# Sharing the first modulation products between VectorE and TensorE, and h(0) between ScalarE and VectorE, in an eight-core encoder step

## The chip, the cores and the metric

The kernel runs on the eight cores of one Trainium2 chip, as one program on all of them. Seven cores work on the prompt, the eighth on the sample. They don't exchange data. The time is the device time of the slowest core in microseconds (us). The engines of a core are named as in the profile: PE is TensorE's matrix product and PEld its weight load, DVE is VectorE, ACT is ScalarE, POOL is GpSimd, and SP issues the transfers.

## The reference

One layer of a streaming encoder trunk. What matters here is its beginning:

```python
mod = (jax.nn.silu(c) @ p["w_ada"][l] + p["b_ada"][l])[:, None, :]
sh1, sc1, g1, sh2, sc2, g2 = jnp.split(mod, 6, axis=-1)
h = rmsnorm(x, p["g_norm1"][l]) * (1.0 + sc1) + sh1
z = h @ p["w_in"][l]        # columns for latents, keys, values, queries, gates
...
x = x + g1 * mix            # mix: three kinds of attention, one output projection
h = rmsnorm(x, p["g_norm2"][l]) * (1.0 + sc2) + sh2
x = x + g2 * f              # f: gated feed-forward with a short convolution
```

All data are float32. D is 1024, so `w_ada` is 1024 x 6144, and the first two of its six column groups (shift and scale, 1024 columns each) stand ahead of the first normed input h.

## The kernel before, in words

Each core holds S = 1024 token slots, in two halves of CW = 512, with the model dimension on the partitions: x and h are KT = 8 tiles of 128 x 1024. In the names below the first digit of F and the argument of h is the half (F12 is half 1, weight tile 2).

**Modulation.** `w_ada` comes as 48 tiles n = 8 g + k of 128 x 1024 (512 KB each): group g (0 shift, 1 scale of the first norm), row block k. The stage `ada` (half a group, four tiles) lets DVE multiply a tile by the column silu_c[k] and add it to one tile of sums, `ada_acc`, in two instructions of 512 columns (L1197 for k = 0, L1200 for the others). When a group is done, PE adds up the 128 partitions: eight products with the sums as the stationary operand and one column of ones as the moving one, `MC0` for the shift, `MC1` and `MR1` for the two halves of the scale (L1576). DVE reads that bank and adds the bias (`write_mod`, stages `mod` and `h`). The sums of group 1 begin only when MC0 is filled, since both groups use the same tile. The first 14 tiles have places of their own (`ada_first`), the rest share two (`ada_raw`): tile n is loaded when tile n - 2 has been used. The places of `ada_first` lie where the split weights `weights_a` come later, so the first split of a weight chunk waits until all 16 tiles are used (L948).

**x.** ACT squares x, PE sums the squares over the partitions (XS0 for half 0: eight products of 512 columns with ones; L1545), ACT makes 1/rms, POOL multiplies half 0 of x by it (L899). The squares of half 1 are first added up by DVE (L1250), with one product XS1.

**h(0).** For each k DVE applies scale and shift (`normed`, L1222), ACT rounds the result to h_hi (L971), and h_lo = h - h_hi is subtracted by DVE for even k and POOL for odd k (`h_low_first`, L703). For h(1) DVE and ACT do it all (L1227, L974, L1238).

**First projections.** A weight chunk is split in the same way (ACT L950, DVE L1176), and each float32 product becomes three of rounded operands (`three`, L1537). F00 to F03 and F10 to F13 are banks of 8 x 3 products of 512 columns, F00 with F01 and then the others one after another, XS1 between F01 and F02, LN0 (squares of the latents) between F10 and F11. T1_t and T2_t follow per 128 tokens (L1611), with the small state products ST (L1624) and MC2 to MC4 between them. T1_1 uses the bank of F13, which DVE must have read (`f_out`, L1283).

**Order.** `plan_uses` gives the order of PE's work and the banks, `plan_stages` the order that ACT, DVE and POOL each go through. On each engine instructions run in the order written, and a wait stops all behind it. SP issues all loads in one order, `load_chunk` waiting for the place of the chunk before it. Chunks use three places in turn.

Of the kernel before, what the change touches and what calls it, by code (L numbers as in the profile page):

```python
# [20 lines left out]
F32 = mybir.dt.float32  # L21
# [46 lines left out]
ADA_FIRST = 14  # L68
M_SLOTS = 4
# [64 lines left out]
def plan_uses():  # L134
# [322 lines left out]
def build(nc, I, O):  # L457
    ctx = ExitStack()
    with ctx:
# [21 lines left out]
        eps = keep("eps", [1])  # L481
        skT = keep("stick_keys", [2, S])
# [34 lines left out]
        h_hi = s1("h_hi", [KT, S], F32R)  # L517
        h_own = s1("h_own", [KT, Q])
# [109 lines left out]
        s_acc = sem("ada_products_added")  # L628
        s_sq = sem("squares_written")
# [11 lines left out]
        s_hpool = sem("h_lo_written_by_pool")  # L641
# [56 lines left out]
        def h_low_first(eng, k, done):  # L698

            eng.wait_ge(s_hn, k + 1)  # L700
            eng.wait_ge(s_hhi, k + 1)
            cols = slice(0, CW)
            eng.tensor_tensor(h_lo[:, k, cols], xT[:, k, cols], h_hi[:, k, cols].bitcast(F32), ALU.subtract)\  # L703
                .then_inc(done, 1)

# [12 lines left out]
        h_count = KT  # L718
# [3 lines left out]
        def _(sp):  # L722
# [8 lines left out]
            def load_ada(n):  # L731
# [3 lines left out]
                if n >= ADA_FIRST + 2:  # L735
                    sp.wait_ge(s_acc, 2 * (n - 2) + 2)
# [23 lines left out]
            for i in range(3, 6):  # L760
                load_chunk(i)
# [50 lines left out]
        def _(pool):  # L812
# [18 lines left out]
            def rope_tile(t):  # L831
                wait_read(pool, f"T1_{t}", "A")
                z = zt[:, t % 2]
                if t == 0:
                    pool.wait_ge(s_cache, 112)
                    pool.wait_ge(s_h, h_count // 2 + h_count)
# [57 lines left out]
            for what, i in STAGES:  # L894
# [41 lines left out]
        def _(act):  # L936
            ch = Chain(act, s_chA)

            def split(i):
# [7 lines left out]
                else:  # L947
                    act.wait_ge(s_acc, 32)  # L948
# [49 lines left out]
            for what, i in STAGES:  # L998
# [168 lines left out]
        def _(dve):  # L1167
            ch = Chain(dve, s_chD)
            dve.memset(eps[:], EPS).then_inc(s_set, 1)
            dve.memset(ones, 1.0).then_inc(s_set, 1)  # L1170
# [8 lines left out]
            def ada(half):  # L1179

                g, at = divmod(half, 2)
                for k in range(4 * at, 4 * at + 4):
                    n = KT * g + k
                    if n < ADA_FIRST:
# [3 lines left out]
                    if k == 0 and g >= 1:  # L1188
                        wait_filled(dve, "MR1" if g == 2 else f"MC{g - 1}")
                        if g == 2:  # L1190
                            wait_filled(dve, "XS1")
                    for side in range(2):
                        cols = slice(512 * side, 512 * side + 512)
                        total = ada_acc[:, cols]
# [3 lines left out]
                        else:  # L1198
                            dve.wait_ge(s_acc, 2 * n + side - 1)
# [4 lines left out]
            def write_mod(n, g, a=0, b=KT):  # L1204
# [8 lines left out]
                if g in (1, 4):  # L1213
# [759 lines left out]
```

## Time and profile before

| | |
|---|---|
| median of three runs | 506.41 us (505.77 to 513.77) |
| span of the profiled execution (core 3, the slowest of eight) | 521.4 us |
| spans of the other cores in it | 490.8 to 518.0 us |
| PE busy | 461.2 us (88%) |
| DVE busy | 226.4 us (43%) |
| ACT busy | 136.3 us (26%) |
| POOL busy | 139.4 us (27%) |
| 16 DMA engines, instruction and data queues | 52.9% |

How to read it: a PE that is busy 88% of the time leaves little elsewhere, but the average hides the first 50 us, where it is mostly idle. Busy time says nothing of which wait ended last, so the stage is read from the order of time of each engine. "x16" is a count of instructions. PE needs two instructions for one float32 product of unrounded operands, one for a product of rounded ones. The granted clock is 1.0 at 2.4 GHz and 0.5 at 1.2 GHz.

### The profile page before, as it was taken

What the parts mean: (1) busy time and instruction counts of PE and PEld (TensorE: products, weight loads), DVE (VectorE), ACT (ScalarE), POOL (GpSimd) and SP (SyncE); (2) the same over time, 40 slices, a digit from 0 to 9 for tenths busy, and PEclk for the clock granted to TensorE, in tenths of its full rate; (3) what the DMA queues carried; (4) which work ended last, traced back from release to release, by engine and by line L of the source; (5) the groups of instructions that cost most, each with busy time, mean ns of one, the idle gap of its engine ahead of it and who ended that gap; (6) DMA issues with size and microseconds to landing.
All of it is one profiled execution on the core that took longest, in us unless ns stands there. A gap on an engine that the chain in (4) does not pass through costs nothing.

```text
span 521.4 us, 6909 instructions; the slowest of 8 cores (490.8 to 521.4 us)
## 1 busy us (share of the span) xinstructions
PE 461.2 (88%) x2766; PEld 415.7 (80%) x2766; DVE 226.4 (43%) x331; ACT 136.3 (26%) x236; POOL 139.4 (27%) x238
## 2 busy tenths in 40 slices
PE   0724899999899979999979999789999999999993
PEld 0224577888788879888757898779999999999992
DVE  0878896865562452573487957531000000000001
ACT  2302577210000021433775750121000000011001
POOL 0161200085645530103112200020454543350000
PEclk9955899999889998999989999987888888888887
DMA  8999445575664369744000000099998666663002
GB/s 235 336 342 311 131 141 152 177 229 181 192 196 127 107 205 319 207 134 162 1 2 0 1 1 1 0 299 334 343 349 295 228 211 193 198 186 113 0 1 46
DMA packets 27598, 87.16 MB, mean 167 GB/s; under 512 B 3120, under 2 KB 5040, under 8 KB 27568
## 3 DMA queue, kind: packets, MB, share of 16 engines
q1 hardware_dynamic: 27568, 86.74, 52.5%
q8 instruction: 22, 0.36, 0.3%
q14 instruction: 8, 0.07, 0.1%
HBM read 85.35 MB, written 1.38 MB: 166 GB/s over the span
## 4 chain that ended last, share of the span: by engine, by line
PE 61%; DVE 17%; DMA 12%; ACT 5%; issue 2%; SPq 1%; DVEq 0%; ACTq 0%
PE psum L1831 21%; PE psum L1529 13%; PE psum L1537 8%; DMA ada_raw<-in_ada 7%; PE psum L1611 5%; DVE ada_sums L1200 5%; DMA ada_first<-in_ada 4%; DVE ention_queries_and_gates L1440 3%; PE psum L1809 3%; PE psum L1791 2%; PE psum L1576 2%; DVE weights_a L1176 2%; PE psum L1750 1%; DMA raw_weights_b<-in_w 1%; PE psum L1762 1%
## 5 line engine op out<-in xcount | busy, mean ns | idle before, releaser
L1831 PE MATMUL psum<-h,raw_weights_c 128*128 128x147 f32 (+1 forms) x512 | 79.6, 329 | 1.8 <-ACT h L1143 1.8
L1831 PEld LDWEIGHTS psum<-h,raw_weights_c 128*128 128x128 f32 x512 | 79.2, 225 | 2.0 <-issue 2.0
L1611 PE MATMUL psum<-weights_a,h_hi 128*128 128x288 f32 (+1 forms) x256 | 68.1, 355 | 0.0
L1200 DVE SCALAR_TENSOR_TENSOR ada_sums<-ada_raw,silu_c,ada_sums 128x512 f32<-128x512 f32 x60 | 46.6, 821 | 32.4 <-DMA ada_raw<-in_ada 32.3
L1503 DVE TENSOR_TENSOR u<-psum,conv_sums 128x441 f32<-128x441 f32 (+1 forms) x8 | 4.6, 580 | 106.2 <-ACT conv_sums L1156 106.2
L1611 PEld LDWEIGHTS psum<-weights_a,h_hi 128*128 128x128 f32 x256 | 45.3, 193 | 5.5 <-issue 0.5
L1537 PE MATMUL psum<-h_hi,weights_a 128*128 128x512 f32 x128 | 44.1, 416 | 2.9 <-DVE h_lo L703 2.3
L1611 PE MATMUL psum<-weights_a,h_lo 128*128 128x288 f32 (+1 forms) x128 | 44.8, 350 | 0.0
L1529 PE MATMUL psum<-u,raw_weights_c 128*128 128x147 f32 x268 | 39.3, 317 | 0.0
L1529 PEld LDWEIGHTS psum<-u,raw_weights_c 128*128 128x128 f32 x268 | 39.1, 215 | 0.0
L1537 PEld LDWEIGHTS psum<-h_hi,weights_a 128*128 128x128 f32 x128 | 25.0, 195 | 12.4 <-DVE h_lo L703 2.8
L824 POOL TENSOR_TENSOR rope_cos_part<-rope_inputs,rope_slots 128x128 f32<-128x128 f32 (+1 forms) x32 | 14.1, 460 | 74.4 <-ACT rope_inputs L1046 46.0
L1576 PE MATMUL psum<-ones,ada_sums 128*128 128x1 f32 x96 | 15.4, 291 | 20.7 <-DVE ada_sums L1200 20.7
L1576 PEld LDWEIGHTS psum<-ones,ada_sums 128*128 128x128 f32 x96 | 15.3, 249 | 21.8 <-DVE ada_sums L1200 21.8
L923 POOL TENSOR_TENSOR residual_squares<-residual_squares 128x149 f32<-128x149 f32 (+1 forms) x12 | 5.5, 462 | 86.0 <-ACT residual_squares L1138 45.4
L1611 PEld LDWEIGHTS psum<-weights_a,h_lo 128*128 128x128 f32 x128 | 24.6, 192 | 2.8
L1537 PE MATMUL psum<-h_lo,weights_a 128*128 128x512 f32 x64 | 25.9, 404 | 0.0
L1545 PE MATMUL psum<-squares,ones 128*128 128x512 f32 x20 | 12.0, 746 | 12.5 <-ACT squares L964 12.5
L1762 PE MATMUL psum<-mla_queries,mla_keys 128*128 128x149 f32 x128 | 21.5, 308 | 1.1 <-DVE mla_probs L1431 0.8
L1507 DVE SCALAR_TENSOR_TENSOR residual<-psum,mod,residual 128x147 f32<-128x147 f32 x8 | 3.0, 371 | 44.2 <-PE psum L1529 44.2
L1762 PEld LDWEIGHTS psum<-mla_queries,mla_keys 128*128 128x128 f32 x128 | 18.2, 196 | 4.5 <-ACT mla_probs L1129 1.4
L873 POOL TENSOR_SCALAR ffn_a<-ffn_a,vectors 128x6 f32<-128x6 f32 (+1 forms) x8 | 2.5, 311 | 64.5 <-ACT ffn_a L1150 64.5
(228 smaller groups left out, 824.5 us busy)
## 6 DMA issues: line engine op xcount, KB each, us to landing
raw_weights_c<-in_w SPq DMA_DIRECT2D x47, 512.0 KB, 7.8
ada_raw<-in_ada SPq DMA_DIRECT2D x34, 512.0 KB, 4.3
raw_weights_a<-in_w SPq DMA_DIRECT2D x26, 512.0 KB, 9.1
raw_weights_b<-in_w SPq DMA_DIRECT2D x17, 512.0 KB, 7.8
ada_first<-in_ada SPq DMA_DIRECT2D x14, 512.0 KB, 18.1
x_slots<-in_x SPq DMA_DIRECT2D x2, 2048.0 KB, 16.6
raw_weights_a<-in_w SPq DMA_DIRECT2D x5, 384.0 KB, 3.6
raw_weights_c<-in_w SPq DMA_DIRECT2D x5, 384.0 KB, 3.9
```

The lines of the kernel that those rows point to most:

```text
L824: pool.tensor_tensor(a4[:, :, a], x4[:, :, a], cos.unsqueeze(1).broadcast_to([P, heads, half]), ALU.mult)
L1176: dve.tensor_tensor(lo[:, 0:n], raw_slots[RAW[i][0]][:, 0:n], hi[:, 0:n].bitcast(F32), ALU.subtract)\
L1200: ins = dve.scalar_tensor_tensor(out=total, in0=w, scalar=silu_c[:, k:k + 1], in1=total, op0=ALU.mult, op1=ALU.add)
L1440: dve.tensor_reduce(col_max[:, 0:hs].rearrange("p h q -> p (h q)"), probs[:, i % 2, :, 0:hs].rearrange("p t h q -> p (h q) t"), AX, ALU.max)\
L1529: ins = pe.matmul(out, raw_slots[RAW[i][0]][:, P * k:P * k + P], moving(k), start=(first and k == 0), stop=(last and k == n - 1))
L1537: ins = pe.matmul(out, w, a, start=(first and k == 0 and j == 0), stop=(last and k == len(pairs) - 1 and j == 2))
L1545: pe.matmul(out, ones, src, start=(k == 0), stop=(k == SUMMED[name] - 1)).then_inc(s_sums, 1)
L1576: ins = pe.matmul(out[:, j:j + 1], ada_acc[:, P * j:P * j + P], ones[:, 0:1], start=True, stop=True)
L1611: ins = pe.matmul(dst, x[:, k, cols], weights(part, k), start=(k == 0 and j == 0), stop=(k == KT - 1 and j == 2))
L1762: ins = pe.matmul(out[:, Q * j:Q * j + Q], kT[:, h, P * t:P * t + P], qT[:, h], start=True, stop=True)
L1809: ins = pe.matmul(out[:, 0:Q], w[:, P * k:P * k + P], mix[:, k], start=(fresh and k == 4), stop=(k == 3))
L1831: ins = pe.matmul(out[:, Q * j + at:Q * j + Q], w[:, P * k:P * k + P], hn[:, k, at:], start=(k == 0), stop=(k == KT - 1))
```

## The change

Tiles 5, 6 and 7 of groups 0 and 1 no longer go through DVE. PE multiplies them itself: each 128 x 128 block is a stationary operand with one column of silu_c as the moving one, added up in the banks MC0, MC1 and MR1 after the products that sum DVE's part. The banks are cleared first by a product with zeros, because blocks of columns are now accumulated over several products. Group 1 has sums of its own, `ada_acc1`. The split of chunk i waits for tiles 2i and 2i + 1 only. In h(0) ACT applies scale and shift for the odd k, DVE for the even ones, and DVE does all subtractions; chunk 1 is split in the middle of h(0). F00 and F01 (and F10 and F11) run by halves of the contraction: four k for the one bank, four for the other, and then the second four of each. XS1 follows F02, LN0 follows F11. Chunk 1 is loaded ahead of the second half of x, and chunk 3 ahead of the caches.

```diff
+ADA_BY_PE = (5, 6, 7)
+ADA_ACC = [n for n in range(48) if n >= 16 or n % KT not in ADA_BY_PE]
+ADA_PE = [n for n in range(16) if n % KT in ADA_BY_PE]
@@ plan_uses
-        if t == 1:
+        if t == 2:
             use("XS1", 6, "A")
-        if t == 0:
+        if t == 1:
             use("LN0", 4, "A")
@@ plan_stages
-    out = [("silu", 0), ("squares", 0), ("x_rstd", 0), ("ada", 0), ("ada", 1), ("mod", 0), ("ada", 2), ("ada", 3),
+    out = [("silu", 0), ("squares", 0), ("x_rstd", 0), ("ada", 0), ("ada", 1), ("ada", 2), ("mod", 0), ("ada", 3),
            ("split", 0), ("mod", 1), ("mod_rest", 1)]
-    out += [("h", 0), ("split", 1), ("squares", 1), ("split", 2), ("split", 3), ("x_rstd", 1), ("h", 1)]
+    out += [("h", 0), ("split", 2), ("squares", 1), ("split", 3), ("x_rstd", 1), ("h", 1)]
@@ SP
             load_chunk(0)
+            load_chunk(1)
             load_x(1)
-            load_chunk(1)
             load_chunk(2)
+            load_chunk(3)
@@ ACT
-                    act.wait_ge(s_acc, 32)
+                    for n in (2 * i, 2 * i + 1):
+                        ada_used(act, n)
+            def h_odd(k):
+                act.wait_ge(s_xr, k + 1)
+                act.wait_ge(s_scale, 1 + k // (KT // 2))
+                act.activation(xT[:, k, 0:CW], xT[:, k, 0:CW], ACT.Identity, bias=shift_ctx[:, k:k + 1],
+                               scale=scale1[:, k:k + 1]).then_inc(s_hnA, 1)
             def h_high(c):
                 for k in range(KT):
                     if c == 0:
+                        if k % 2 == 0:
+                            h_odd(k + 1)
+                            act.wait_ge(s_hn, k // 2 + 1)
+                        else:
+                            act.wait_ge(s_hnA, k // 2 + 1)
                         act.activation(h_hi[:, k, cols], xT[:, k, cols], ACT.Copy).then_inc(s_hhi, 1)
+                        if k == 3:
+                            split(1)
@@ DVE
                     n = KT * g + k
+                    if n in ADA_PE:
+                        continue
+                elif what == "h" and i == 0:
+                    for k in range(0, KT, 2):
+                        if k == KT // 2:
+                            write_mod("MR1", 1, KT // 2, KT)
+                        normed(0, k)
+                        if k:
+                            h_low(0, k - 2)
+                            h_low(0, k - 1)
+                        if k == KT // 2:
+                            split(1)
+                    h_low(0, KT - 2)
+                    h_low(0, KT - 1)
@@ POOL
-                elif what == "h" and i == 0:
-                    for k in range(1, KT, 2):
-                        h_low_first(pool, k, s_hpool)
@@ PE
+            def ada_block(n, js):
+                g, k = divmod(n, KT)
+                pe.wait_ge(s_ada1[n] if n < ADA_FIRST else s_ada[n % 2], 16)
+                w = ada_first[:, n] if n < ADA_FIRST else ada_raw[:, n % 2]
+                for j in js:
+                    ins = pe.matmul(mod_bank(g, j)[:, j:j + 1], w[:, P * j:P * j + P], silu_c[:, k:k + 1],
+                                    start=False, stop=(k == KT - 1 and j == js[-1]))
+                return ins
@@ PE, MC0 and MC1
+                    if name == "MR1":
+                        ada_block(KT + KT - 1, range(half, KT)).then_inc(s_full, 1)
+                        continue
+                    pe.wait_ge(s_acc, acc_done(g))
+                    if g < 2:
+                        for b in {0: ("MC0",), 1: ("MC1", "MR1")}[g]:
+                            pe.matmul(bank(b)[:, 0:KT], ones, zeros[:], start=True, stop=False)
+                    for j in range(KT):
+                        ins = pe.matmul(mod_bank(g, j)[:, j:j + 1], acc_of(KT * g)[:, P * j:P * j + P], ones[:, 0:1],
+                                        start=(g >= 2), stop=(g >= 2))
+                    if g < 2:
+                        for n in [n for n in ADA_PE if n // KT == g and n in PE_NO]:
+                            ada_block(n, range(KT)).then_inc(s_adape, 1)
+                        ins = ada_block(KT * g + KT - 1, range(half if g == 1 else KT))
@@ PE, F
+                    ts, half = ((0, 1) if t == 0 else (t,)), KT // 2
+                    for ks in ([range(half), range(half, KT)] if t == 0 else [range(KT)]):
+                        for tile in ts:
+                            for k in ks:
```

## Rows read from the trace of the kernel before

**Rows 1.** The page of core 3, part 2: the span in 40 slices of 13.0 us.

```profile
PE   0724899999899979999979999789999999999993
...
PEclk9955899999889998999989999987888888888887
```

**Rows 2.** The chain of waits, core 3: start us, us, what.

```profile
47.20 0.56 DVE x_slots L1222
...
54.60 0.69 DVE h_lo L703
...
67.72 16.66 PE psum L1537 x72
```

**Rows 3.** The timeline of DVE, core 3: start us, us, instruction, count, idle before and releaser.

```profile
13.30 0.88 DVE L1197 TENSOR_SCALAR ada_sums<-ada_first,silu_c 128x512 f32<-128x512 f32 x2 [9.62 <-DMA ada_first<-in_ada]
...
24.41 3.11 DVE L1200 SCALAR_TENSOR_TENSOR ada_sums<-ada_first,silu_c,ada_sums 128x512 f32<-128x512 f32 x2 [0.23 <-DMA ada_first<-in_ada]
31.19 0.17 DVE L1208 TENSOR_TENSOR mod<-psum,vectors 128x8 f32<-128x8 f32 x1 [3.66 <-PE psum L1576]
...
32.38 2.84 DVE L1197 TENSOR_SCALAR ada_sums<-ada_first,silu_c 128x512 f32<-128x512 f32 x2
35.14 6.70 DVE L1200 SCALAR_TENSOR_TENSOR ada_sums<-ada_first,silu_c,ada_sums 128x512 f32<-128x512 f32 x10
...
45.67 1.23 DVE L1176 TENSOR_TENSOR weights_a<-raw_weights_a,weights_a 128x1024 fp32r<-128x1024 f32 x1 [1.18 <-ACT weights_a L950]
46.81 0.15 DVE L1208 TENSOR_TENSOR mod<-psum,vectors 128x4 f32<-128x4 f32 x1
```

**Rows 4.** The timeline of POOL and ACT, core 3.

```profile
23.93 11.01 POOL L899 TENSOR_TENSOR x_slots<-x_slots,x_rstd 128x512 f32<-128x512 f32 x8 [23.50 <-ACT x_rstd L957]
...
56.75 1.15 ACT L971 ACTIVATE h_hi<-x_slots 128x512 fp32r<-128x512 f32 x2 [1.74 <-DVE x_slots L1222]
```

**Rows 5.** The timeline of PE, core 3, the first 70 us.

```profile
12.53 9.93 PE L1545 MATMUL psum<-squares,ones 128*128 128x512 f32 x16 [12.53 <-ACT squares L964]
...
44.54 3.58 PE L1576 MATMUL psum<-ones,ada_sums 128*128 128x1 f32 x16 [13.39 <-DVE ada_sums L1200]
...
66.44 1.12 PE L1545 MATMUL psum<-ada_sums,ones 128*128 128x512 f32 x2 [0.24 <-DVE ada_sums L1250]
```

**Rows 6.** Busy time by windows, core 3: PE, PEld, DVE, ACT, POOL, clock, DMA, GB/s.

```profile
49.30:55.00 5.70, 5.65 (x12) 3.56 (x12) 5.01 (x8) 2.29 (x4) 2.32 (x2) 0.50 0.99 308
139.60:140.60 1.00, 0.95 (x9) 0.95 (x9) 0.33 (x1) 0.00 (x0) 0.92 (x6) 0.99 0.14 53
140.60:147.20 6.60, 6.60 (x21) 5.54 (x22) 2.65 (x5) 0.00 (x0) 0.55 (x3) 0.50 0.60 174
```

**Rows 7.** The timeline of DVE, core 3, from h(1) on.

```profile
68.99 1.42 DVE L1227 SCALAR_TENSOR_TENSOR x_slots<-x_slots,scale,x_rstd 128x512 f32<-128x512 f32 x2 [0.19 <-ACT x_rstd L957]
...
80.13 0.75 DVE L1238 SCALAR_TENSOR_TENSOR h_lo<-x_slots,mod,h_hi 128x512 fp32r<-128x512 f32 x1 [0.51 <-ACT h_hi L974]
...
92.85 2.92 DVE L1200 SCALAR_TENSOR_TENSOR ada_sums<-ada_raw,silu_c,ada_sums 128x512 f32<-128x512 f32 x4 [4.11 <-DMA ada_raw<-in_ada]
...
103.08 0.68 DVE L1283 COPY stick_keys<-psum 128x512 f32<-128x512 f32 x1
...
112.66 3.67 DVE L1200 SCALAR_TENSOR_TENSOR ada_sums<-ada_raw,silu_c,ada_sums 128x512 f32<-128x512 f32 x4 [4.50 <-DMA ada_raw<-in_ada]
```

**Rows 8.** The timeline of PE, core 3, from T1_1 (104.61) on.

```profile
104.61 0.43 PE L1611 MATMUL psum<-weights_a,h_hi 128*128 128x288 f32 x2
...
117.33 1.84 PE L1576 MATMUL psum<-ones,ada_sums 128*128 128x1 f32 x16
...
139.65 2.77 PE L1576 MATMUL psum<-ones,ada_sums 128*128 128x1 f32 x16 [2.14 <-DVE ada_sums L1200]
```

**Rows 9.** The timeline of PE on two other cores: core 7, then core 0.

```profile
13.90 9.79 PE L1545 MATMUL psum<-squares,ones 128*128 128x512 f32 x16 [13.90 <-ACT squares L964]
...
107.46 0.50 PE L1611 MATMUL psum<-weights_a,h_hi 128*128 128x288 f32 x2 [1.20 <-DVE stick_keys L1283]
```

More of the change, by code:

```diff
@@ L68 @@
 ADA_FIRST = 14
+ADA_BY_PE = (5, 6, 7)
+ADA_ACC = [n for n in range(48) if n >= 16 or n % KT not in ADA_BY_PE]
+ACC_NO = {n: i for i, n in enumerate(ADA_ACC)}
+ADA_PE = [n for n in range(16) if n % KT in ADA_BY_PE]
+PE_NO = {n: i for i, n in enumerate(n for n in ADA_PE if n % KT != KT - 1)}
 M_SLOTS = 4
@@ L481, in build @@
         eps = keep("eps", [1])
+        zeros = keep("zeros", [KT])
         skT = keep("stick_keys", [2, S])
@@ L696, in wait_bank_free @@
                     wait_read(eng, before[0], by)
[L698 to L704, printed above, removed]
         class Chain:
@@ L717, in build, with ada_used, acc_done, acc_of @@
         own = slice(CTX, S)
-        h_count = KT
+        hn0 = KT // 2
+        def ada_used(eng, n):
+            if n in ACC_NO:
+                eng.wait_ge(s_acc, 2 * ACC_NO[n] + 2)
+            elif n in PE_NO:
+                eng.wait_ge(s_adape, PE_NO[n] + 1)
+            else:
+                wait_filled(eng, ("MC0", "MR1")[n // KT])
+        def acc_done(g):
+            return 2 * ACC_NO[max(n for n in ADA_ACC if n // KT == g)] + 2
+        def acc_of(n):
+            return (ada_acc1 if n // KT == 1 else ada_acc)[:]
         block = ctx.enter_context(nc.Block())
@@ L758, in _ @@
             sp.dma_start(rope_t[:].rearrange("p a n -> p (a n)"), I["rope"]).then_inc(s_cache, 16)
-            for i in range(3, 6):
+            for i in range(4, 6):
                 load_chunk(i)
@@ L1549, in chunk_tiles, with mod_bank @@
                 return hi.rearrange("p (k n) -> p k n", n=width), lo.rearrange("p (k n) -> p k n", n=width)
+            def mod_bank(g, j):
+                return bank("MR1") if g == 1 and j >= KT // 2 else bank(f"MC{g}")
+            def ada_block(n, js):
[6 more added lines that the diff above has]
+                return ins
             def own_tile(name, j):
@@ L1580, in _ @@
                     c, t = int(name[1]), int(name[2])
-                    wait_chunk(t)
-                    wait_bank_free(pe, name)
-                    hi, lo = chunk_tiles(t)
+                    if t == 1:
+                        continue
+                    ts, half = ((0, 1) if t == 0 else (t,)), KT // 2
                     cols = slice(CW * c, CW * c + CW)
-                    for k in range(KT):
-                        if t == 0:
-                            if c == 0:
-                                pe.wait_ge(s_hpool if k % 2 else s_h, k // 2 + 1)
-                            else:
-                                pe.wait_ge(s_h, h_count // 2 + k + 1)
-                        ins = three(out, [((hi[:, k], lo[:, k]), (h_hi[:, k, cols], h_lo[:, k, cols]))],
-                                    k == 0, k == KT - 1)
-                    ins.then_inc(s_full, 1)
+                    for ks in ([range(half), range(half, KT)] if t == 0 else [range(KT)]):
+                        for tile in ts:
+                            if ks[0] == 0:
+                                wait_chunk(tile)
+                                wait_bank_free(pe, f"F{c}{tile}")
+                            hi, lo = chunk_tiles(tile)
+                            for k in ks:
+                                if tile == 0:
+                                    pe.wait_ge(s_h, KT * c + k + 1)
+                                ins = three(bank(f"F{c}{tile}"),
+                                            [((hi[:, k], lo[:, k]), (h_hi[:, k, cols], h_lo[:, k, cols]))],
+                                            k == 0, k == KT - 1)
+                            if ks[-1] == KT - 1:
+                                ins.then_inc(s_full, 1)
                 elif name[:2] == "LN":
```

62 lines of the change are left out of this document (33 added, 29 removed).

## The prediction

> **What bounds the kernel now.** I read the views in this order. The page's 40 slices [rows 1] say where TensorE (PE) is not full: in the first five slices, and the granted clock is halved in two of them. From about 68 us on PE is busy almost without a gap, so time can be won or lost only ahead of that, or in how later waits move. The span profiled is 521.4 us on core 3; the median of the runs is 506.41 us. The profiled execution is the longer because its clock stays at 0.8 in the last ten slices, a stage that this change does not touch. I therefore work out a difference in the first 140 us of core 3 and add it to 506.4.
>
> What sets the end of the first stage is read from DVE's own order of time [rows 3], and the chain of waits runs through the same lines: the sums on VectorE (DVE) that multiply the modulation tiles (n = 0 to 15, eight for the shift, group 0, and eight for the scale, group 1), then PE's sixteen products of MC0, then again DVE to 44.5 us, and then the split of weight chunk 0. The time to watch is when DVE reads MC1, because h(0) starts there: 46.81 us [rows 3]. I call it T0. DVE had been stopped from 27.5 to 31.2 us, waiting for MC0.
>
> **The first stage, part by part.** Tiles land one each (24.41 - 13.30)/7 = 1.59 us: tile 0 at 13.3, tile 7 at 24.4, so tile 8 at 26.0, tile 12 at 32.3 and tile 15 at 37.1 [rows 3].
>
> What leaves DVE: tiles 5, 6, 7, 13, 14, 15. A tile costs it 6.70/5 = 1.34 us, but 3.11 us (tile 7) or 2.84 us (tile 8) while GpSimd scales x, 23.93 to 34.94 us [rows 3, 4]. That scaling stays. New DVE order: tile 8 from 26.0 to 28.8, tile 9 to 31.9, tile 10 to 35.0, tile 11 to 36.3, reading MC0 0.5, tile 12 to 38.2. DVE's sums are ready 6.3 us sooner than 44.5. The second sum tile is what lets it go on before MC0 is read.
>
> What PE gets: each tile is 8 products of float32, and the trace shows 8 such products as 16 instructions: 3.58 us for 16 at the low clock, 0.224 each [rows 5], and 1.84 us, 0.115 each, at the full one [rows 8]. MC0: the squares leave PE free at 12.53 + 9.93 = 22.46 us [rows 5]. Then 2 instructions that clear the bank, 16 that add up the lanes, 48 for three tiles. With the clock low from about 24.5 us, as it was in this trace, that is 17 at 0.115 and 49 at 0.224: full at 35.5 us, just ahead of DVE (36.3). All low: 37.3; all high: 30.1. MC1: 4 that clear two banks, 16 sums, 32 for tiles 13 and 14, 8 for half of tile 15: 60 instructions, none before 38.2 us. At 0.224 they take 13.4 us: T0 = 51.6. At 0.115, 6.9 us: 45.1.
>
> Everything thus hangs on PE's clock from 38.2 on. PE has idled since 35.5, and it starts low. What lifts it? In the stretch 49.3 to 55.0 us products of 512 columns ran at 0.50 and the clock was up at 55. From 44.54 us on PE was busy for 3.58 us with the one-column products of L1576, in a slice whose clock is 5 tenths, and the clock did not rise [rows 1, 5]. The best row is the later one: at 139.6 to 140.6 us PE is busy with L1576 and the clock falls to 0.50 in the middle of that burst, and it stays there to 147.2 although PE never pauses [rows 6]. So one-column products seem to count for little, and I take 0.224: T0 is 4.8 us later. The Trainium skill (TensorE: Matmul & The Clock Gate, part 1 on the clock gate) says that the lower clock is the default and that sustained activity of PE releases it; by that, a burst of 13 us would be released on its way, which is rival 1; the row at 140 us speaks against it.
>
> The split of chunk 0 costs nothing: chunk 0 follows the sixteen tiles, at about 38.7, ScalarE's part (1.18 of waiting on DVE) and DVE's 1.23 [rows 3] put its end at 41.1, under the MC1 burst. Without that cover it would cost up to 2.4. Before, it ended at 46.9 and was itself what MC1's read stood behind.
>
> **h(0), counted from T0.** ScalarE now does 12 operations (4 odd tiles, 8 roundings) at about 0.6 [rows 4] plus split(1), about 1.1: last h_hi at T0 + 8.7. DVE does 4 normed at 0.56, 8 subtractions at 0.69 [rows 2] and split(1) 1.23, with waits: h_lo 0 and 1 at + 2.3 and + 3.0, 2 and 3 at + 4.5 and + 5.2, chunk 1 at + 6.4, the last h_lo at + 9.8. PE starts F00 at + 2.3; the first half of tile 0, 12 products, is at low clock: 5.65 with its waits [rows 6], some 5.1 without, to + 7.4; then 12 products at 0.231 for each of the three remaining halves (16.66/72 [rows 2]): + 15.7. That is 3.7 sooner than before (PE fell idle 0.24 ahead of 66.44: T0 + 19.4 [rows 5]). F02 follows without a wait, to + 21.2. But XS1 now stands behind F02, so the second half's squares, which DVE has ready at + 16.6, are summed at + 21.2; before at T0 + 19.6. With full clock in F00 it would be + 20.2. So h(1) is 0.6 to 2.4, say 1.6 us later against T0.
>
> **What comes after.** From h(1) on the order on DVE is unchanged and tight: h(1) 68.99 to 80.88, splits, tiles 16 and 17, a wait of 4.11 for tile 18, whose load goes out only when tile 16 is used, then work without a gap to f_out(1,3), done at 103.76, and tile 22 at 112.66 [rows 7]. So 22.9 us pass from the end of h(1) to the read of F13, whatever PE does, and T1_1 needs that bank: core 0 shows it as a wait of 1.20 at 107.46 us [rows 9]. PE, ahead by now, ends F13 and T1_0 sooner: h(1)'s last tile, 0.7 for it, 2.8 for F11's last half, 11.1 for F12 and F13, 0.6 for LN0, 3.2 for T1_0 put it at 18.4, and it idles 4.5 us. A wait of 2.14 us ahead of 139.65 was enough for the clock to fall [rows 6, 8]; I expect low clock for about 5 us of T1_1 and T2_0, a loss of 2.5. PE reached MC2 at 117.33, 36.4 after h(1)'s end and 12.7 after T1_1's start [rows 8]; now 22.9 + 12.7 + 2.5 = 38.1, some 1.5 later (1 sooner if there is no low clock, 3.5 later if it lasts the 7 us of [rows 6]). DVE's tile 23 (116.3, at + 35.4) does not bind. From MC2 on both kernels are the same, stalls for tiles included.
>
> SP: chunk 3 waits for chunk 0's split (about 41 us), and behind it in SP's queue the caches, the tables and chunks 4 and 5, and then tiles 16 and 17, are due only with f_out(0,2) and ada(4), behind h(1) on DVE, beyond 80 us: no cost; if that cover were gone, what is late next is skT's sum. Chunk 1 ahead of x's second half: it is needed at T0 + 4. Moving GpSimd's four subtractions away frees nothing that is waited for.
>
> Sum: + 4.8 (MC1) + 1.6 (XS1 behind F02, low clock) + 1.5 (idle before T1_1) = + 7.9 us: 506.4 + 7.9 = 514.3. On core 3: 529.3.
>
> **Rivals.**
> 1. *The clock rises inside the burst of MC1.* For it: the clock does rise under products of 512 columns; against it: [rows 6]. After 5.7 us, as at 49.3: 25 instructions low, 35 high, 9.6 us, T0 = 47.8, + 1.0; F00 starts at full clock, + 0.6; T1_1 + 1.5. Total + 3.1: 509.5. Chance 0.17.
> 2. *PE's gain carries.* If the order on DVE has slack that I don't see (tile 18 landing sooner, say), the 3.7 us that PE gains on F00 and F01 stay, and with a high clock T0 is 45.1: - 1.7 - 3.7 = - 5.4: 501. Against it: the wait at 107.46 and DVE without gaps from 92.85 to 108. Chance 0.10, 0.05 of it beyond 2% faster.
> 3. *MC0 becomes the gate* (slower). MC0, the read of it, tile 12 and MC1 are one chain. On core 7 the squares end at 23.69 [rows 9]; all 66 instructions low put MC0 at 38.5, 2.2 us behind DVE's tile 11. It decides from MC0 later than 36.3 on. Total + 10.1 and more: 516.5 to 520. For it: 35.5 is only 0.8 short of it. Chance 0.18.
> 4. The forecast, 510 to 518: chance 0.55.
>
> **Numbers.** The ends: MC1 at 0.115 to 0.224, XS1 0.6 to 2.4, T1_1 - 1 to + 3.5, MC0 up to 2.2. The range 504 to 519 leaves out most of rival 2 and a tail above. Two per cent, about what can be told from no change, is 10.1 us: slower from 516.5, faster below 496.3. Slower: 0.14 of rival 3 and 0.12 of the forecast, 0.26. Faster 0.05. Within 2%: 0.69.
>
> **What would show it.** Right: DVE reads MC1 at 51 to 52 us, the clock at 0.50 from 38 to then; MC0's last product before 36.5; h(1) begins near 75.4; a wait of 3 to 5 us ahead of T1_1, with the clock low behind it; tile 22 near 119. Wrong: MC1 read before 48; XS1 earlier against MC1 than 19.6 us; no wait at T1_1. The surest way for me to be wrong is the clock in the burst.

## The result, and the profile after

The changed kernel takes 509.17 us (median of five runs, 508.43 to 532.02); the kernel before, now with five runs, 505.77 us. The ratio is 1.0095 with an interval of 1.0053 to 1.0136, so the change costs 4.8 us (0.95% of 505.8; by the interval 2.7 to 6.9). The forecast was + 7.9 us, and 514.3.

Single cores scatter by several us, so the times of landmarks are given as the mean of the eight cores of a profiled execution, read from each core's timeline of DVE and PE. The ratio leaves out executions in which pairs of cores ran at a lower mean clock (about 0.89 in place of 0.945), so it gives 4.8 us and not the 3.4 between the medians, and as most executions on the chips of the later experiments had such cores, I compare there the spans of cores of like clock.

| mean of eight cores, us | before | after | moved |
|---|---|---|---|
| DVE reads MC1 (T0) | 47.80 | 52.67 | + 4.9 |
| h(1) starts | 69.98 | 76.05 | + 6.1 |
| DVE reads F13 | 105.52 | 111.17 | + 5.6 |
| MC2 is full: DVE starts tile 24 | 121.31 | 128.88 | + 7.6 |
| DVE starts tile 32 | 144.19 | 151.08 | + 6.9 |
| PE idle between 85 and 135 us | 0.73 | 5.13 | + 4.4 |

First the page of the changed kernel (core 1, the slowest, span 506.6 us), in 40 slices of 12.7 us; it answers to [rows 1].

```profile
span 506.6 us, 7091 instructions; the slowest of 8 cores (500.9 to 506.6 us)
...
PE   0978999958999999799996999997899999999991
...
PEclk9955699998998999999999899999899999999996
```

PE is now nearly full in slices 2 to 4, where it partly idled before, and the clock is at half, or little above, in slices 3 to 5: the work was moved to PE and PE did most of it slowly. The 5 in slice 9 (101 to 114 us) is new: PE idles there.

The timeline of DVE on core 1, from the second group on (start, us, instruction, count, idle before and releaser), answers to [rows 3, 7].

```profile
26.40 1.89 DVE L1230 TENSOR_SCALAR ada_sums_second<-ada_first,silu_c 128x512 f32<-128x512 f32 x2 [4.99 <-DMA ada_first<-in_ada]
28.22 10.12 DVE L1233 SCALAR_TENSOR_TENSOR ada_sums_second<-ada_first,silu_c,ada_sums_second 128x512 f32<-128x512 f32 x6
38.26 0.15 DVE L1241 TENSOR_TENSOR mod<-psum,vectors 128x8 f32<-128x8 f32 x1
...
38.71 1.41 DVE L1233 SCALAR_TENSOR_TENSOR ada_sums_second<-ada_first,silu_c,ada_sums_second 128x512 f32<-128x512 f32 x2
40.04 1.22 DVE L1209 TENSOR_TENSOR weights_a<-raw_weights_a,weights_a 128x1024 fp32r<-128x1024 f32 x1
53.18 0.16 DVE L1241 TENSOR_TENSOR mod<-psum,vectors 128x4 f32<-128x4 f32 x1 [11.91 <-PE psum L1607]
...
59.85 2.62 DVE L1270 TENSOR_TENSOR h_lo<-x_slots,h_hi 128x512 fp32r<-128x512 f32 x4
...
76.87 1.42 DVE L1263 SCALAR_TENSOR_TENSOR x_slots<-x_slots,scale,x_rstd 128x512 f32<-128x512 f32 x2 [5.74 <-ACT x_rstd L975]
```

DVE has its part of group 1 ready at 40.1 us (38.71 + 1.41), some 4 us sooner than before, and MC0 no longer stops it: at 38.26 it reads MC0 without a wait. But then it stands idle for 11.91 us until PE has MC1. The split of chunk 0 (40.04) lies under that wait, as forecast. The last h_lo of h(0) is done at 62.5, 9.3 us after T0 (forecast 9.8).

PE on the same core answers to [rows 5]:

```profile
23.70 0.28 PE L1641 MATMUL psum<-zeros,ones 128*128 128x8 f32 x2
23.84 1.93 PE L1643 MATMUL psum<-ones,ada_sums 128*128 128x1 f32 x16
25.63 9.71 PE L1607 MATMUL psum<-silu_c,ada_first 128*128 128x1 f32 x48
40.18 1.02 PE L1641 MATMUL psum<-zeros,ones 128*128 128x8 f32 x4 [4.84 <-DVE ada_sums_second L1233]
41.05 3.55 PE L1643 MATMUL psum<-ones,ada_sums_second 128*128 128x1 f32 x16
44.47 3.55 PE L1607 MATMUL psum<-silu_c,ada_first 128*128 128x1 f32 x16
47.88 6.96 PE L1607 MATMUL psum<-silu_c,ada_raw 128*128 128x1 f32 x32
...
74.43 1.02 PE L1592 MATMUL psum<-ada_sums,ones 128*128 128x512 f32 x2
```

MC0 is full at 35.3 (forecast 35.5), 3 us ahead of DVE. MC1's burst starts at 40.18, and DVE can read the first half 13.0 us later (forecast 13.4). The sums of XS1 come at 74.43, which is T0 + 21.25 (forecast + 21.2).

The windows of the same core show the clock (length, PE busy, PEld, DVE, ACT, POOL, clock, DMA share, GB/s):

```profile
23.70:26.40 2.70, 2.70 (x26) 2.69 (x25) 0.00 (x0) 1.32 (x2) 1.07 (x1) 1.00 0.93 337
26.40:35.30 8.90, 8.90 (x43) 8.85 (x42) 8.90 (x7) 0.00 (x0) 8.90 (x7) 0.50 1.01 347
40.20:44.50 4.30, 4.30 (x21) 4.30 (x21) 1.06 (x1) 0.00 (x0) 0.00 (x0) 0.50 1.05 336
44.50:47.90 3.40, 3.40 (x18) 3.40 (x18) 0.00 (x0) 0.00 (x0) 0.00 (x0) 0.50 0.98 277
47.90:54.80 6.90, 6.90 (x33) 6.86 (x33) 1.33 (x4) 1.17 (x2) 0.00 (x0) 0.50 0.98 302
55.00:58.00 3.00, 2.17 (x5) 1.81 (x6) 2.93 (x7) 3.00 (x5) 0.00 (x0) 0.50 0.45 166
58.00:62.00 4.00, 4.00 (x14) 3.15 (x14) 3.96 (x7) 4.00 (x8) 0.00 (x0) 0.69 0.36 95
62.00:66.00 4.00, 4.00 (x19) 3.34 (x18) 3.02 (x5) 2.92 (x6) 0.00 (x0) 1.00 0.26 55
```

PE is busy without a gap from 40.2 to 54.8 and stays at 0.50, and it had fallen to 0.50 at 26.4 in the middle of the other burst. All eight cores show 0.50 between 40.5 and 52 us. On this core it comes back only at about 60.6, under F00's products of 512 columns.

Last, PE at T1_1, which answers to [rows 8, 9]:

```profile
115.38 0.82 PE L1688 MATMUL psum<-weights_a,h_hi 128*128 128x288 f32 x2 [7.68 <-DVE stick_keys L1330]
...
118.39 0.50 PE L1688 MATMUL psum<-weights_a,h_hi 128*128 128x288 f32 x2
```

Here PE waits 7.68 us for DVE to read F13, the bank that T1_1 needs; on the other cores it is 3.9 to 5.8, 5.1 on the mean of all (forecast 3 to 5). The first 3 us behind the wait run at the low clock on this core, 3 to 6 us on the others.

### The profile page after: what moved, and what is told of

The parts are those of the page before. It is cut to its first block, busy times and chain, and to the rows that moved or that the text cites. A ratio compares the mean times of both kernels' runs of the same rounds, so it can differ in the third digit from the quotient of the medians.

```text
span 506.6 us, 7091 instructions; the slowest of 8 cores (500.9 to 506.6 us)
## 1 busy us (share of the span) xinstructions
PE 451.9 (89%) x2868; PEld 408.6 (81%) x2868; DVE 218.5 (43%) x320; ACT 138.5 (27%) x240; POOL 138.9 (27%) x234
## 3 DMA queue, kind: packets, MB, share of 16 engines
q1 hardware_dynamic: 27568, 86.74, 54.8%
## 4 chain that ended last, share of the span: by engine, by line
PE 65%; DVE 14%; DMA 10%; ACT 5%; issue 2%; SPq 1%; DVEq 0%; ACTq 0%
PE psum L1908 18%; PE psum L1576 11%; PE psum L1688 10%; PE psum L1584 8%; DMA ada_raw<-in_ada 4%; DMA ada_first<-in_ada 4%; DVE ention_queries_and_gates L1487 4%; PE psum L1886 2%; DMA raw_weights_a<-in_w 2%; PE psum L1643 2%; PE psum L1868 2%; PE psum L1607 2%; DVE ada_sums_second L1233 2%; DVE ada_sums L1233 2%; PE psum L1827 1%
## 5 line engine op out<-in xcount | busy, mean ns | idle before, releaser
L1908 PE MATMUL psum<-h,raw_weights_c 128*128 128x147 f32 (+1 forms) x512 | 67.5, 293 | 1.8 <-ACT h L1175 1.8
L1908 PEld LDWEIGHTS psum<-h,raw_weights_c 128*128 128x128 f32 x512 | 66.7, 193 | 2.4 <-issue 2.0
L1233 DVE SCALAR_TENSOR_TENSOR ada_sums<-ada_raw,silu_c,ada_sums 128x512 f32<-128x512 f32 x56 | 44.5, 838 | 33.8 <-DMA ada_raw<-in_ada 33.8
L1584 PE MATMUL psum<-h_hi,weights_a 128*128 128x512 f32 x128 | 43.0, 412 | 1.4 <-DVE h_lo L1270 1.0
L1576 PE MATMUL psum<-u,raw_weights_c 128*128 128x147 f32 x268 | 34.0, 288 | 0.0
L1576 PEld LDWEIGHTS psum<-u,raw_weights_c 128*128 128x128 f32 x268 | 33.8, 189 | 0.0
L1592 PEld LDWEIGHTS psum<-squares,ones 128*128 128x128 f32 x20 | 4.4, 240 | 19.4 <-issue 15.7
L919 POOL TENSOR_TENSOR x_slots<-x_slots,x_rstd 128x512 f32<-128x512 f32 x8 | 12.5, 1591 | 24.9 <-ACT x_rstd L975 24.9
L968 ACT ACTIVATE weights_a<-raw_weights_a 128x1024 fp32r<-128x1024 f32 (+1 forms) x11 | 10.8, 1001 | 26.2 <-DMA raw_weights_a<-in_w 26.2
## 6 DMA issues: line engine op xcount, KB each, us to landing
raw_weights_c<-in_w SPq DMA_DIRECT2D x47, 512.0 KB, 12.7
```

The lines of the kernel that those rows point to most:

```text
L919: pool.tensor_tensor(xT[:, k, 0:CW], xT[:, k, 0:CW], rb[:, 0:CW], ALU.mult).then_inc(s_xr, 1)
L968: act.activation(hi[:, 0:n], raw_slots[slot][:, 0:n], ACT.Copy).then_inc(s_whi, 1)
L1233: ins = dve.scalar_tensor_tensor(out=total, in0=w, scalar=silu_c[:, k:k + 1], in1=total, op0=ALU.mult, op1=ALU.add)
L1576: ins = pe.matmul(out, raw_slots[RAW[i][0]][:, P * k:P * k + P], moving(k), start=(first and k == 0), stop=(last and k == n - 1))
L1584: ins = pe.matmul(out, w, a, start=(first and k == 0 and j == 0), stop=(last and k == len(pairs) - 1 and j == 2))
L1592: pe.matmul(out, ones, src, start=(k == 0), stop=(k == SUMMED[name] - 1)).then_inc(s_sums, 1)
```

## The experiments

**Theory.** The loss is made of MC1's burst on PE at the low clock (+ 4.8), of XS1 behind F02 (+ 1.6) and of PE's idle time ahead of T1_1 (+ 1.5). **Rivals:** one-column products are slow whatever the clock; the sums, the cleared banks or the halves cost the time, not PE's tiles; the early loss is made up for later.

### The burst: three, one or no tile on PE

The changed kernel itself, on the chip of the next three:

> The changed kernel again, as the yardstick for the others of this group. Both theories expect the same of it: 1.006 to 1.014 of the kernel before, DVE reading MC1 at 52.7 us (mean of the cores, 47.6 before) and using tile 24 at 129 (121.3 before).

T0 53.21, h(1) at 76.95, tile 24 at 130.43, PE idle between 85 and 135 us 5.56: the picture of the first profile again.

No tile on PE; VectorE adds up all sixteen, all else as changed:

```diff
-ADA_BY_PE = (5, 6, 7)
+ADA_BY_PE = ()
@@ PE, MC and MR: sixteen one-column products in all, no cleared bank
+                    for j in range(half, KT) if name == "MR1" else range(half if g == 1 else KT):
+                        ins = pe.matmul(out[:, j:j + 1], acc_of(KT * g)[:, P * j:P * j + P], ones[:, 0:1],
+                                        start=True, stop=True)
```

> The change with all sixteen tiles on VectorE and the rest of it kept (own sums for group 1, h(0) on ScalarE and VectorE, halves). Theory P (TensorE's burst at the low clock is the loss): MC1 read at 45.8 us on the mean of the cores, 7 earlier than in the change, tile 24 at 122, and the time 0.995 to 1.003 of before. Rival H (the loss is in the new order behind MC1: XS1 behind F02, the idle before T1_1): MC1 is read earlier, but tile 24 stays at 126 or later and the time at 1.006 or more.

One tile of each group on PE:

```diff
-ADA_BY_PE = (5, 6, 7)
+ADA_BY_PE = (7,)
```

> The change with only tiles 7 and 15 on TensorE. Theory P: each tile costs TensorE 3.6 us and saves VectorE 1.34, so the burst of MC1 is 32 instructions, 7.2 us, from 41.7 on: MC1 read at 48.0 to 49.2 us, between the change (52.7) and none (45.8), tile 24 at 124 to 125.5, the time 1.001 to 1.006. Rival H: tile 24 at 126 or later, as in the change.

| mean of eight cores, us | T0 | h(1) starts | tile 24 | spans of cores with clock 0.925 or more, against before (499.2) |
|---|---|---|---|---|
| three tiles (the change) | 53.21 | 76.95 | 130.43 | + 6.4 |
| one tile | 49.30 | 72.94 | 125.90 | + 2.4 |
| no tile | 47.53 | 71.07 | 123.50 | + 1.5 |

DVE and PE of the kernel with no tile on PE, core 1:

```profile
39.67 2.74 DVE L1233 SCALAR_TENSOR_TENSOR ada_sums_second<-ada_first,silu_c,ada_sums_second 128x512 f32<-128x512 f32 x4
42.32 2.74 DVE L1233 SCALAR_TENSOR_TENSOR ada_sums_second<-ada_raw,silu_c,ada_sums_second 128x512 f32<-128x512 f32 x4
47.02 0.16 DVE L1241 TENSOR_TENSOR mod<-psum,vectors 128x4 f32<-128x4 f32 x1 [0.82 <-PE psum L1635]
```

```profile
45.11 3.57 PE L1635 MATMUL psum<-ones,ada_sums_second 128*128 128x1 f32 x16 [11.00 <-DVE ada_sums_second L1233]
```

A tile costs DVE 1.37 us (2.74 for two) and PE 3.55. With the tiles gone, MC1 is read 5.7 us sooner and all that follows moves with it: h(1) by 5.9, tile 24 by 6.9. With one tile the gap of 5.7 is two thirds closed (3.9). So PE's tiles are the + 4.8, at 1.8 to 2 us each, the clearing products that they need (1.02 us at 40.18) included; the sums, the second sum tile and the halves cost T0 nothing on balance. T0 came 1.7 us later than I had expected of the kernel with no tile: tiles 5 to 10 run beside GpSimd's scaling of x (23.30 to 36.09 us on core 1), which I had priced too low. PE's idle time ahead of T1_1 stays at 4.9 us in this kernel, and h(1) starts 23.5 us after T0, as in the change: the second and the third term do not come from the burst.

### Is it the clock? Wide products between the one-column ones

Products of 512 columns are put ahead of each of PE's tiles and into its wait for DVE; nobody reads what they write.

```diff
@@ ada_block
+                for _ in range(2):
+                    pe.matmul(bank("F00"), ones, w[:, 0:512], start=True, stop=True)
                 for j in js:
@@ MC1, ahead of the wait for DVE's sums
+                    if g == 1:
+                        pe.wait_ge(s_ada1[13], 16)
+                        for _ in range(8):
+                            pe.matmul(bank("F00"), ones, ada_first[:, 13, 0:512], start=True, stop=True)
```

> The change with products added whose result nobody reads: two of 512 columns (float32, two instructions each) ahead of each modulation tile on TensorE, eight between MC0 and MC1. They only cost time, unless they lift the clock. Theory P with the clock as its cause: the granted clock is 1.0 in the burst of MC1 for most of it, which takes 10 to 12 us instead of 14.0 although it does more, and MC1 is read at 49 to 51 us. Rival W (the one-column product costs 0.224 us for another reason than the clock): the burst takes 17 us or more and MC1 is read after 56.

PE on core 1 in this kernel (timeline), then the windows of core 1, then of core 3:

```profile
35.20 7.13 PE L1640 MATMUL psum<-ada_first,ones 128*128 128x512 f32 x16
42.17 0.51 PE L1647 MATMUL psum<-zeros,ones 128*128 128x8 f32 x4
42.53 1.93 PE L1649 MATMUL psum<-ones,ada_sums_second 128*128 128x1 f32 x16
44.32 1.96 PE L1607 MATMUL psum<-ada_first,ones 128*128 128x512 f32 x4
46.12 1.84 PE L1609 MATMUL psum<-silu_c,ada_first 128*128 128x1 f32 x16
```

```profile
44.00:48.00 4.00, 4.00 (x26) 3.04 (x26) 0.00 (x0) 0.00 (x0) 0.00 (x0) 1.00 1.04 339
48.00:52.00 4.00, 4.00 (x22) 2.81 (x22) 0.00 (x0) 0.00 (x0) 0.00 (x0) 1.00 0.99 278
...
44.00:48.00 4.00, 4.00 (x21) 2.71 (x21) 0.00 (x0) 0.00 (x0) 0.00 (x0) 0.87 1.06 333
48.00:52.00 4.00, 4.00 (x18) 3.75 (x17) 0.00 (x0) 0.00 (x0) 0.00 (x0) 0.50 0.98 303
```

On core 1 the same sixteen one-column instructions take 1.84 us where they took 3.55 in the change. On core 3, after the clock had fallen, they take 3.41 in this very kernel. So the clock is their price, and not the number of columns or the load of the stationary block. PE was equally busy in both kernels; what differs is the width of what it multiplied. The clock stayed at 1.00 through the burst on five of the eight cores, dipped for a while on core 0, and fell to 0.50 and stayed there on cores 3 and 6, in the middle of a mixed burst, so the cure isn't sure. It doesn't pay either: T0 is 57.16 on the mean (54.7 on the five cores, 62.2 and 63.5 on cores 6 and 3), where I had expected 49 to 51. By the mean that is rival W's number (after 56), but not its mechanism, as the 1.84 shows. A float32 product of 512 columns is two instructions of 0.446 us (7.13/16) and I had counted half. The spans of the cores at the higher clock are 509.2 us, 3.6 above the change's. Without the fillers, sixty instructions at 0.115 would be 6.9 us in place of the 13.0 measured: even at full clock MC1 would be read near 47 us (40.18 + 6.9), which is about the T0 of before. Written in this order, PE's tiles had nothing to win here, only 5 us to lose.

One rival design was not run. In the change PE stands idle for 4.7 to 7.7 us ahead of MC1's burst, waiting for DVE's sums, and its clearing products and all three tiles come behind that wait. The fillers of this experiment, which wait for tile 13, began at 35.2 us on core 1, so that tile's blocks and the clearing could have filled most of the wait. By the rows of the change that would take up to 3.55 + 1.02 = 4.6 us off MC1, an estimate: the 5 us are the price of the tiles at the low clock and in this order, and how much of it another order saves is not shown.

### XS1 behind F02

XS1 goes back between the tiles F01 and F02; all else as changed:

```diff
-        if t == 2:
+        if t == 1:
             use("XS1", 6, "A")
```

> The change with XS1 put back ahead of F02. In the change h(1) starts 23.4 us after DVE's read of MC1, before it was 22.2. Theory X (TensorE reaches XS1 late, since F02 stands ahead of it): h(1) starts 19.5 to 20.5 us after the read, because the squares are ready at + 16.7, and everything behind it is 3 us sooner: tile 24 at 126 us instead of 129 to 130. Rival: the gain ahead of h(1) is eaten by tile 18's transfer or by F02 and F03 coming later, and tile 24 stays at 129.

T0 is 52.83, h(1) starts 19.3 us behind it, and tile 24 comes at 122.44: more than I had expected (19.5 to 20.5, and 126). It was then run again beside the change on another chip:

> The changed kernel itself, as the measure for the three others on this chip. All theories: DVE reads MC1 at 52.5 to 53.5 us (mean of the cores), h(1) starts 23.4 us behind it, tile 24 is used at 129 to 130.5 us, PE idles 5 us between 85 and 135 us; the time 3 to 7 us above the kernel before.

> The change with XS1 back between F01 and F02, nothing else, now beside the change on one chip. Theory M (XS1 behind F02 is the larger part of the loss, the burst of MC1 the smaller): T0 stays at 52.7, h(1) starts 19.3 us behind it, tile 24 at 122 to 123.5, the time 3 to 6 us below the change's and within 2 us of the kernel before. Rival B (the burst of MC1 sets the loss, XS1's place is made up for later): tile 24 moves, but the time stays within 1.5 us of the change's.

DVE on core 3 of this kernel, then PE:

```profile
73.23 1.42 DVE L1263 SCALAR_TENSOR_TENSOR x_slots<-x_slots,scale,x_rstd 128x512 f32<-128x512 f32 x2 [1.33 <-ACT x_rstd L975]
...
123.48 0.88 DVE L1230 TENSOR_SCALAR ada_sums<-ada_raw,silu_c 128x512 f32<-128x512 f32 x2 [0.61 <-PE psum L1643]
```

```profile
70.67 1.12 PE L1592 MATMUL psum<-ada_sums,ones 128*128 128x512 f32 x2 [0.81 <-DVE ada_sums L1287]
...
108.77 0.50 PE L1688 MATMUL psum<-weights_a,h_hi 128*128 128x288 f32 x2 [0.19 <-DVE stick_keys L1330]
```

and PE and DVE on core 3 of the change, run beside it:

```profile
73.21 1.02 PE L1592 MATMUL psum<-ada_sums,ones 128*128 128x512 f32 x2
...
110.94 0.82 PE L1688 MATMUL psum<-weights_a,h_hi 128*128 128x288 f32 x2 [4.47 <-DVE stick_keys L1330]
```

```profile
75.66 1.41 DVE L1263 SCALAR_TENSOR_TENSOR x_slots<-x_slots,scale,x_rstd 128x512 f32<-128x512 f32 x2 [5.35 <-ACT x_rstd L975]
```

T0 stays at 52.90, as with the burst it must. But h(1) starts 19.3 us after T0 in place of 23.5 (52.98 to 76.47 in the change), DVE's wait ahead of it falls from 5.35 to 1.33, tile 24 comes at 122.66 in place of 129.45, and PE idles 0.37 us between 85 and 135 in place of 5.23. One line gives back 6.8 of the 8.1 us that the change is late at tile 24 there, though the burst is still in the kernel. It removes the second and the third term together: PE has F02 still to multiply while DVE works on h(1), and so it is not early at T1_1.

### The other parts

T1_1 in bank 7, which DVE frees three tiles sooner:

```diff
-    use("T1_1", 0, "A")
+    use("T1_1", 7, "A")
```

> The change with T1_1 in bank 7 instead of bank 0, so that it need not wait until VectorE has read F13. Theory T (the idle of 5.1 us ahead of T1_1 and the low clock behind it cost 1.5 to 2.5): T1_1 is done inside the gap, the wait moves to T2_0 or LN1 and is 2 to 3 us, tile 24 is used 2 to 3 us earlier than in the change (129 to 130). Rival: tile 23's transfer sets MC2 by then, and tile 24 comes at most 1 us earlier.

PE's idle time fell to 3.09, and tile 24 came at 126.83, 2 to 3.6 us sooner. The wait only moved, to T2_0 (2.61 on the mean, now for DVE's split of a weight chunk) and MC2: DVE is late with everything from F13 on, not with one bank.

F00 and F01 each over the whole contraction, one after the other:

```diff
-                    if t == 1:
-                        continue
-                    ts, half = ((0, 1) if t == 0 else (t,)), KT // 2
+                    ts, half = (t,), KT // 2
```

> The change with F00 and F01 (and F10, F11) one after another again instead of by halves. My working says that the halves bring PE 2 to 3 us on F00 and F01, and that this reaches XS1 (it stands behind them), but not what comes after h(1). So h(1) starts 25.5 to 26.5 us after the read of MC1 instead of 23.4, and tile 24 comes 2 to 3 us later than in the change. Rival: the halves bring nothing, since h(0) sets the pace: h(1) and tile 24 within 0.5 us of the change.

h(1) starts 23.96 us after T0 in place of 23.4: ahead of h(1) the halves were worth 0.6 us, not the 2 to 3 I had expected. h(0)'s faster part is therefore mostly the sharing of its operations between ScalarE and VectorE.

Behind h(1) the halves cost more than that. I had expected tile 24 to come 2 to 3 us later without them, the rival within 0.5 us, and it came at 126.90, 2 us sooner than in the first profile of the change (128.88) and 3.5 sooner than in the second. T1_1 starts at the same time in both (112.0 us on the mean). But without halves PE comes to it later and waits only 1.3 to 2.6 us, and on seven of eight cores the clock then stays at 1.00, where it is at 0.50 behind the 3.9 to 7.7 us of the change. From T1_1's start to tile 24 it takes 14.7 us on each of these seven cores, 16.2 on core 6, where the clock did fall, and 16.9 on the mean of the change: the low clock behind T1_1 costs about 2 us, which the prediction had at 2.5. With XS1 moved back there is no such wait, and nothing of the kind is lost with halves.

The kernel before, with sums of its own for group 1, so that DVE need not wait for MC0:

```diff
-        ("ada", 1), ("mod", 0), ("ada", 2),
+        ("ada", 1), ("ada", 2), ("mod", 0),
-                    if k == 0 and g >= 1:
+                    if k == 0 and g >= 2:
-                        total = ada_acc[:, cols]
+                        total = (ada_acc1 if g == 1 else ada_acc)[:, cols]
```

> The kernel before with one part of the change: sums of its own for group 1, so that VectorE goes on with tile 8 before MC0 is filled and read. VectorE saves the stop of 3.7 us, but the tiles that it does in its place fall into GpSimd's scaling, where they take twice as long: MC1 is read at 46 to 47 us instead of 47.8, and tile 24 at 119.5 to 120.5 (121.3 before); 0.997 to 1.001 of before. Rival: the stop is saved whole, MC1 is read at 44.2.

T0 47.30 and tile 24 at 120.34, half a us and one us sooner than before; 516.7 against 517.16 us, no difference that can be told. The 3.66 us wait of [rows 3] is little loss in itself: when it goes, DVE's next tiles fall into GpSimd's scaling and take longer (8.08 us for six operations on core 1, where ten took 6.70 behind it).

On this chip the mean over all spans was 508.1 for before, 509.8 with XS1 moved back, 512.9 with T1_1 in bank 7, 513.6 without halves and 507.6 for the last. So of the three edits of the change, XS1's place alone brought it near before. The change itself was not run on this chip, and the 2 us that the other two gained at tile 24 can't be told in the spans.

### Both losses taken out

```diff
-ADA_BY_PE = (5, 6, 7)
+ADA_BY_PE = ()
-        if t == 2:
+        if t == 1:
             use("XS1", 6, "A")
```

> The change with no tile on PE (VectorE adds up all sixteen) and XS1 back between F01 and F02: the two suspected losses both taken out; what is left is h(0) on ScalarE and VectorE, the two sum tiles and the halves. If the two add up (5.5 us for the burst, 4 to 7 for XS1): T0 at 47.3 to 47.8, h(1) at 66.5 to 67.2 (3 us ahead of before), tile 24 at 117 to 118.5 (before 121.3), and the time 2 to 5 us below the kernel before, 6 to 10 below the change. Rival L (something later sets the end, so that an early gain is lost at the next wait for DVE or for a load): tile 24 comes early, but the time is within 1.5 us of the kernel before.

And the same with tiles 7 and 15 on PE:

> As the last, but PE multiplies one tile of each group (7 and 15) and VectorE the seven others. By the burst theory a tile on PE costs more than it saves: 28 one-column instructions at 0.224 behind the last sum are 6.3 us against the 3.6 of before, while VectorE is ready about 1.3 us sooner per tile: T0 at 49 to 49.8, tile 24 at 119 to 120.5, the time 1 to 2 us above the kernel with no tile on PE. If one tile pays after all (VectorE's time counts for more), T0 is below 47 and the time is the lowest of the four.

DVE on core 2 of the first of them:

```profile
47.37 0.16 DVE L1241 TENSOR_TENSOR mod<-psum,vectors 128x4 f32<-128x4 f32 x1 [0.82 <-PE psum L1635]
...
66.65 1.41 DVE L1263 SCALAR_TENSOR_TENSOR x_slots<-x_slots,scale,x_rstd 128x512 f32<-128x512 f32 x2 [1.33 <-ACT x_rstd L975]
...
118.36 0.88 DVE L1230 TENSOR_SCALAR ada_sums<-ada_raw,silu_c 128x512 f32<-128x512 f32 x2 [1.06 <-PE psum L1635]
```

Spans on this chip, over all executions, of the cores with a clock of 0.925 or more and of those with 0.875 to 0.905; landmarks are means of eight cores (those of before from its first profile):

| | T0 | h(1) | tile 24 | spans, higher clock | spans, lower clock |
|---|---|---|---|---|---|
| before | 47.80 | 69.98 | 121.31 | 496.6 | 523.6 |
| the change | 52.98 | 76.47 | 129.45 (+ 8.1) | 502.0 (+ 5.4) | 530.9 (+ 7.3) |
| XS1 moved back | 52.90 | 72.19 | 122.66 (+ 1.4) | 497.6 (+ 1.0) | 524.9 (+ 1.3) |
| and no tile on PE | 47.26 | 66.54 | 117.93 (- 3.4) | 494.0 (- 2.6) | 519.8 (- 3.8) |
| and one tile on PE | 48.99 | 68.28 | 118.92 (- 2.4) | 494.4 (- 2.2) | 521.3 (- 2.3) |

The standard errors of these means are 0.4 to 1.6 us. The two repairs add up at h(1) (9.9 us together, 5.9 and 4.3 alone) and nearly at tile 24 (11.5 together, 6.9 and 6.8 alone), and in both columns the span follows tile 24 at 0.65 to 1.1 us per us. The rest of the change (h(0) over ScalarE and VectorE, the second sum tile, the halves) is then a gain of about 3 us, which its two costly parts had hidden; which part of the rest brings it was not separated. The medians of whole executions, which the clock of the slowest pair of cores sets, were 527.05 without both losses, 540.07 with one tile on PE and 527.49 for before; so this version is ahead by like cores, by an amount that the median does not tell from nothing. One tile on PE is no better than none: T0 is 1.7 us later.

## Why the forecast held, and where not

| step | forecast | measured |
|---|---|---|
| MC1 read | + 4.8 | + 4.9 |
| h(1) against T0 | + 1.6 | + 1.2 |
| h(1) to MC2 | + 1.5 | + 1.5 (51.3 to 52.8 us) |
| at MC2 | + 7.9 | + 7.6 |
| MC2 to the end | 0 | - 2 to - 3 |
| time | + 7.9 | + 4.8 |

- **MC1's burst:** right in size and cause. The clock was at 0.50 throughout, as the row at 140 us of [rows 6] had suggested. The Trainium skill (TensorE: Matmul & The Clock Gate, Part 1) has it that activity releases the lower clock. The trace agrees for the products of 512 columns (on core 1 the clock is up 5 us after they begin at 55.84) and not for the one-column ones, busy for 14 us without a rise; here the measurement decides.
- **Luck in the match:** + 4.9 is the mean of eight cores. The working was done on core 3, which was the earliest of the eight before (46.81 against 47.80 on the mean); there T0 went to 52.98, + 6.2, and not to 51.6. On the same core h(1) began at 77.4 and tile 22 was used at 120.8, where the prediction's signs said 75.4 and 119.
- **DVE's part:** mis-sized. I had tiles 8 to 11 from 26.0 to 36.3; on core 1 they ran from 26.4 to 38.3, since GpSimd's scaling slowed tile 11 too. Group 1 was ready at 40.1, not 38.2. The error is small against before because T0 of before differs by core too (46.8 to 48.3).
- **MC0 as the gate (rival 3):** did not happen. The same slow tiles give MC0 3 us of room, and DVE read it without a wait.
- **XS1:** the net + 1.6 was right (+ 1.2), but it was the sum of a gain and a loss. h(0) gained 2.9 us (22.2 to 19.3) and XS1's place took 4.1 and brought the idle time at T1_1 besides. The forecast counted the idle time as a consequence of PE being ahead; the experiment shows that the same edit causes both.
- **The wait that lets the clock fall:** the prediction took "A wait of 2.14 us" ahead of 139.65 as enough. Waits of 1.3 to 2.6 us ahead of T1_1, in the kernel without halves, left the clock at 1.00 on seven of eight cores, so that wait alone is a poor reason; behind it stood one-column products. The low clock behind T1_1 came all the same, since the waits were 3.9 to 7.7 us. (By its own terms the sum was 38.1 - 36.4 = 1.7, not 1.5.)
- **The end:** this is the step that failed. "From MC2 on both kernels are the same, stalls for tiles included" carried + 7.9 to the end unchanged. DVE's timeline, on the cores with an undisturbed clock, shows the shift melting: + 7.2 at tile 24 (+ 7.6 over all eight cores), + 6.9 at tile 32, + 6.5 at 164 us, + 5.9 between 200 and 300, + 5.5 at DVE's last instruction. No one wait takes it; PE's stalls ahead of the sums at 150 us and for the weights at 200 us are as long as before (1.5 and 1.6, 2.3 and 2.5). What absorbs it stays open. The interval of the total (2.7 to 6.9 us) holds the 5.5 but not the 7.9.
- **The other side:** rival 1, the clock rising inside the burst, gave 509.5 us, nearest of all to the 509.2 measured, and its mechanism is refuted by every window from 40 to 52 us. Only the trace tells that from the forecast; the total time would have picked the wrong reason.

## What to carry to other kernels

Do not price work moved to TensorE at its full clock if it is made of products of one column: a busy TensorE stayed at half speed here for as long as nothing wider ran, and a tile that cost VectorE 1.4 us cost TensorE 3.6. Look also at what could stand ahead of a wait: here all of it stood behind. When a change's parts nearly cancel in the sum, test them one at a time: here one line about the order of a small sum was worth 4.4 to 6.0 us of time, and without it and the tiles on TensorE the rest of the change was a gain. And an early shift need not arrive whole: of 7.2 us at tile 24 a quarter had gone by VectorE's last instruction.

## What the runs showed of the hardware that was not expected

- A float32 product of one column takes the same 0.115 us an instruction at the full clock whether it stands in a burst or between wide ones, and 0.222 at the low clock. The clock fell at 26.4 us with PE fully busy, and, on core 3 of the kernel with fillers, at about 47 us, although products of 512 columns stood between; on five other cores it did not fall.
- VectorE's multiply-and-add of 512 columns took 0.70 us alone (1.41 for two) and 1.69 beside GpSimd's scaling (10.12 for six), and GpSimd's eight operations took 12.45 us on that core where they took 11.18 in the kernel before: both engines lose by the overlap.
- From the start of DVE's last pass over h to the end of the span, which is little but the stores of the output, the profiled change took 6.6 to 10.1 us (six of its cores 9.4 to 10.1), the kernel before 6.2 to 7.7, and the change on two other chips 6.4 to 8.5 and 6.6 to 10.7. The code there is the same. So 3 us of a span can lie in the last stores alone, another reason to compare a stage by its landmarks.
- Waits of 1.3 to 2.6 us ahead of T1_1 left the clock at 1.00 on seven of eight cores; behind one of 2.08 us it was at 0.50, and behind the waits of 3.9 to 7.7 us in the change on all eight.
